# One state-space layer: the scan woven into the z projection, both directions in one masked product

### Which function is being tuned?

```python
SSM_INNER, SSM_HEADS, SSM_HEAD_DIM, SSM_GROUPS, SSM_STATE, SSM_CHUNK = 2048, 32, 64, 4, 128, 128

def ssd_scan(x, dt, a, bm, cm, h0):
    ...
    xd = (x * dt[..., None]).reshape(b, nc, L, g, r, p)
    da = (dt * a).reshape(b, nc, L, g, r).transpose(0, 3, 4, 1, 2)
    a_cs = jnp.cumsum(da, axis=-1)
    seg = jnp.where(lower, a_cs[..., :, None] - a_cs[..., None, :], -jnp.inf)
    decay_in = jnp.exp(seg)
    cb = jnp.einsum("bclgn,bcsgn->bgcls", cc, bc)
    y_diag = jnp.einsum("bgcls,bgrcls,bcsgrp->bclgrp", cb, decay_in, xd)
    decay_to_end = jnp.exp(a_cs[..., -1:] - a_cs)
    chunk_states = jnp.einsum("bcsgn,bgrcs,bcsgrp->cbgrpn", bc, decay_to_end, xd)
    ...
    y_off = jnp.einsum("bclgn,cbgrpn,bgrcl->bclgrp", cc, h_start, jnp.exp(a_cs))

def ssd_mixer(hx, hc, ...):
    # p = h @ w_in -> z, xbc, dt; xbc = silu(depthwise_conv(xbc)) -> xs, bm, cm; dt = softplus(dt + dt_bias)
    ...
    y_x = d * xx
    for direction in range(2):
        # context first, the latent scan starts from its final state; direction 1 flipped
        y_x = y_x + maybe_flip(yx_d, rev)
    y = y * silu(z); y = rms_norm(y in 4 groups of 512); return y @ w_out
```

### Which lines change?

The input projection's order is B, dt, C, x and then z. The time-step chain runs on VectorE after the sixth chunk's convolution, and the terms that do not need x (the products of B and C, the cumulative sums) follow between the x chunks. A segment product now holds four heads for one chunk of tokens and has a depth of 64 rows: for each direction one product gives log decays for both sides of the diagonal, ScalarE copies one bank, VectorE takes the minimum of the two, and one exponential of 128 x 2048 serves a group. GpSimd makes from the masked B-C products of both directions and the time steps one mix for each group, chunk and half (`mix`), VectorE multiplies it by the decays, and a single set of diagonal products per group serves both directions, against x itself. z is computed token-major, in four quarter-contraction chunks for each group, and the scan steps of that group are placed between them. The norm of y is made token-major with a per-partition scale, and y is turned after it. The out projection runs over the first half of its inputs for all eight tiles, then over the second half; the last group's y is turned after the fifth tile of the first half. VectorE makes `wlo` from the tenth chunk of the input projection on (`C_VEC`).

```diff
-C_VEC = C_OUT1 + 2
+C_VEC = C_IN1 + 9
...
-        zT = arena("zT", [P, ZT, NLAT])
+        T01 = arena("T01", [P, 2, 2, HPG, P])
+        th = over("th", r_h, 0, [P, 2 * KT, T])
+        zx = over("zx", r_ada, 0, [P, 2, HPG, P])
+        segm = over("segm", r_ada, 4 * GW, [P, 4, 4, P])
...
+            for j in range(5, 25):
+                conv(j, j - 1)
+                if j == 5:
+                    tok_out(3)
+                if j >= 10:
+                    tok_out(j - 6)
+                if j == 11:
+                    act.wait_ge(sums_done, 1)
+                    nc.scalar.activation(EX[:, :], bank[6][:, 0:384], ACT.Exp).then_inc(decays, 1)
+                if 17 <= j < 21:
+                    f_copy(0, j - 17)
+                if j == 22:
+                    seg_exp(0)
+            for g in range(GROUPS):
+                zc = C_IN1 + 25 + 4 * g
+                hi(zc + 2)
+                if g:
+                    seg_exp(g)
+                else:
                     tok_out(19)
...
+            def spread_decays(g, c2):
+                gp.wait_ge(ac_ready, 2)
+                if g:
+                    gp.wait_ge(fg_done, 4 * (g - 1) + 2 * c2 + 2)
+                a = acp[:, c2, :].rearrange("p (a n) -> p a n", a=1).broadcast_to([P, HPG, P])
+                i = per_head(pv[:, PV_IDX + g * HPG:PV_IDX + (g + 1) * HPG], P)
+                nc.gpsimd.tensor_tensor(zx[:, c2], a, i, ALU.mult).then_inc(zx_ready, 1)
+            parts = [0]
+            def mix(g, q):
+                c2, h = q // 2, 4 * (q % 2)
+                if g >= 2:
+                    gp.wait_ge(chunk_used, C_IN1 + 25)
+                if parts[0]:
+                    gp.wait_ge(t_ready, parts[0] // 2)
+                dst = mix_of(g, c2, h, 4)
+                for d in range(2):
+                    cb = CBm[:, d, c2, g, :].rearrange("p (a n) -> p a n", a=1).broadcast_to([P, 4, P])
+                    col = 32 * d + g * HPG + h
+                    w = per_head(dt_[:, 2 + c2, col:col + 4], P)
+                    nc.gpsimd.tensor_tensor((ttmp[:, :, :], dst)[d], cb, w, ALU.mult).then_inc(t_part, 1)
+                parts[0] += 2
+                gp.wait_ge(t_part, parts[0])
+                nc.gpsimd.tensor_tensor(dst, dst, ttmp[:, :, :], ALU.add).then_inc(t_ready, 1)
+            def prep_x(g, d):
+                idx = 2 * g + d
+                gp.wait_ge(tok_ready, 8 + 4 * g)
+                if idx:
+                    gp.wait_ge(states, 2 * idx)
+                for n in range(3):
+                    w = dtW[:, 3 * d + n, g * HPG:(g + 1) * HPG]
+                    nc.gpsimd.tensor_tensor(heads(xs_[:, n, :]), x_of(SPANS[3 * d + n][1], g), per_head(w), ALU.mult)\
+                        .then_inc(x_ready, 1)
+            def skip_x(g):
+                if g:
+                    gp.wait_ge(y_turned, 2 * g)
+                dd = per_head(pv[:, PV_D + g * HPG:PV_D + (g + 1) * HPG])
+                for c2 in range(2):
+                    nc.gpsimd.tensor_tensor(heads(sqb[:, c2, :]), x_of(2 + c2, g), dd, ALU.mult).then_inc(xd_ready, 1)
...
+            for c in range(C_IN1, C_VEC):
                 lo(c)
-            gp.wait_ge(tok_ready, 20)
+            gp.wait_ge(cbm_ready, 4)
+            gp.wait_ge(dt_chain, 17)
+            mix(0, 0)
+            mix(0, 1)
+            spread_decays(0, 0)
+            spread_decays(0, 1)
+            mix(0, 2)
+            mix(0, 3)
             gp.wait_ge(dtw_ready, 1)
-            gp.wait_ge(chunk_used, C_OUT1)
-            for q in range(8):
-                prep_x(q)
+            prep_x(0, 0)
+            for q in range(4):
+                mix(1, q)
+            spread_decays(1, 0)
+            spread_decays(1, 1)
+            prep_x(0, 1)
+            skip_x(0)
+            mix(2, 0)
+            mix(2, 1)
+            prep_x(1, 0)
+            spread_decays(2, 0)
+            mix(2, 2)
+            spread_decays(2, 1)
+            mix(2, 3)
+            prep_x(1, 1)
+            mix(3, 0)
+            prep_x(2, 0)
+            spread_decays(3, 0)
+            skip_x(1)
+            spread_decays(3, 1)
+            mix(3, 1)
+            prep_x(2, 1)
+            mix(3, 2)
+            prep_x(3, 0)
+            mix(3, 3)
+            skip_x(2)
+            prep_x(3, 1)
+            skip_x(3)
...
+            def seg_min(g, q):
+                dve.wait_ge(f_copied, 4 * g + q + 1)
+                s = segm[:, q].rearrange("p a n -> p (a n)")
+                vec.tensor_tensor(s, bank[1 if g else 7][:, :], s, ALU.min).then_inc(seg_ready, 1)
+            def decay_mix(g):
+                dve.wait_ge(e_ready, g + 1)
+                for q in range(4):
+                    dve.wait_ge(t_ready, 4 * g + q + 1)
+                    m = mix_of(g, q // 2, 4 * (q % 2), 4)
+                    vec.tensor_tensor(m, segm[:, q], m, ALU.mult).then_inc(m_ready, 1)
...
+            def sum_y(g):
+                dve.wait_ge(toff_ready, 4 * g + 4)
+                for c2 in range(2):
+                    vec.tensor_tensor(scr[:, c2, :], scr[:, c2, :], scr[:, 2 + c2, :], ALU.add).then_inc(y_part, 1)
+                for c2 in range(2):
+                    dve.wait_ge(y_part, 4 * g + c2 + 1)
+                    dve.wait_ge(xd_ready, 2 * g + c2 + 1)
+                    vec.tensor_tensor(sqb[:, c2, :], sqb[:, c2, :], scr[:, c2, :], ALU.add).then_inc(y_part, 1)
+                for c2 in range(2):
+                    dve.wait_ge(y_part, 4 * g + c2 + 3)
+                    dve.wait_ge(ydiag_done, 2 * g + c2 + 1)
+                    vec.tensor_tensor(sqb[:, c2, :], sqb[:, c2, :], bank[6 + c2][:, :], ALU.add).then_inc(y_full, 1)
+                for c2 in range(2):
+                    dve.wait_ge(y_full, 2 * g + c2 + 1)
+                    dve.wait_ge(z_ready, 2 * g + c2 + 1)
+                    vec.tensor_tensor(sqb[:, c2, :], sqb[:, c2, :], zs[:, c2, :], ALU.mult).then_inc(gated, 1)
+            def scale_y(g):
+                dve.wait_ge(y_std, g + 1)
+                vec.reciprocal(yrst[:, 2 * g:2 * g + 2], ystd[:, 2 * g:2 * g + 2]).then_inc(y_rst, 1)
+                dve.wait_ge(y_rst, g + 1)
+                for c2 in range(2):
+                    n = 2 * g + c2
+                    vec.tensor_scalar(sqb[:, c2, :], sqb[:, c2, :], yrst[:, n:n + 1], None, ALU.mult)\
+                        .then_inc(y_scaled, 1)
...
+            conv(5, 4)
+            time_steps()
+            conv(6, 5)
             dve.wait_ge(lo_ready, C_VEC)
+            for j in range(7, 25):
+                lo(C_IN1 + j + 2)
+                conv(j, j - 1)
+                if j == 9:
+                    mask_cb()
+                if j == 11:
+                    log_decays()
+                if j == 12:
+                    weigh_steps()
+                if 18 <= j < 22:
+                    seg_min(0, j - 18)
+            for g in range(GROUPS):
+                zc = C_IN1 + 25 + 4 * g
+                lo(zc + 2)
+                if g:
+                    sum_y(g - 1)
+                    state_next(g, 0)
+                    decay_mix(g)
+                    if g < 3:
+                        seg_min(g + 1, 0)
+                else:
+                    decay_mix(0)
+                    seg_min(1, 0)
+                    state_next(0, 0)
+                lo(zc + 3)
+                carry_out(g, 0)
+                if g:
+                    scale_y(g - 1)
+                if g < 3:
+                    seg_min(g + 1, 1)
+                lo(zc + 4)
+                state_next(g, 1)
+                if g < 3:
+                    seg_min(g + 1, 2)
+                lo(zc + 5)
+                if g:
+                    split_y(g - 1)
+                carry_out(g, 1)
+                if g < 3:
+                    seg_min(g + 1, 3)
             lo(C_OUT1 + 2)
             lo(C_OUT1 + 3)
...
+            sum_y(3)
+            scale_y(3)
             clear_sum(3)
-
-            def scale_y(g):
-                dve.wait_ge(y_back, g + 1)
-                for k in range(4 * g, 4 * g + 4):
-                    last = vec.scalar_tensor_tensor(out=zT[:, k, :], in0=zT[:, k, :],
-                                                    scalar=pv[:, PV_YG + k:PV_YG + k + 1],
-                                                    in1=bank[2 + g][:, 0:NLAT], op0=ALU.mult, op1=ALU.mult)
-                last.then_inc(y_full, 1)
-
-            def split_y(g):
-                dve.wait_ge(y_hi, g + 1)
-                vec.tensor_tensor(ylo[:, 4 * g:4 * g + 4, :], zT[:, 4 * g:4 * g + 4, :],
-                                  yhi[:, 4 * g:4 * g + 4, :].bitcast(F32), ALU.subtract).then_inc(y_lo, 1)
-
-            scale_y(0)
-            scale_y(1)
-            split_y(0)
-            dve.wait_ge(y_std, 4)
-            vec.reciprocal(yrst[:, 6:8], ystd[:, 6:8]).then_inc(y_rst, 1)
-            dve.wait_ge(y_rst, 2)
-            spread(scr[:, 3, 0:NLAT], yrst[:, 6:8]).then_inc(y_bc, 1)
-            scale_y(2)
-            split_y(1)
```

(175 more changed lines are left out.)

565 lines of the change are left out of this document (239 added, 326 removed).

### What does the profiler show before the change?

How to read it: one execution, slowest core, us unless ns; L and a number is a source line. 1 busy time by engine, 2 the same in 40 slices (tenths; PEclk the granted TensorE clock), 3 DMA queues, 4 the chain that set the end, 5 groups by cost and what they waited for, 6 DMA issues and landing times.

```text
span 1280.4 us, 17087 instructions
## 1 busy us (share of the span) xinstructions
PE 1187.3 (93%) x6196; PEld 945.7 (74%) x6196; DVE 744.2 (58%) x1082; ACT 510.0 (40%) x858; POOL 410.8 (32%) x185
## 2 busy tenths in 40 slices
PE   6889889897999999999998999997889898999999
PEld 1468653375788888778886788897556587999999
DVE  1688885557598889844114222244467765655544
ACT  2623433533423222322223445463756434544433
POOL 0243210032465555654442433474744200000000
PEclk9889987898999999999998999997989889999999
DMA  9353441033355555654332232343100035455566
GB/s 367 149 187 132 148 132 50 1 110 121 104 192 183 194 185 177 211 171 164 91 101 66 83 98 83 98 164 100 50 1 1 1 103 161 155 190 181 172 180 176
DMA packets 50874, 167.44 MB, mean 131 GB/s; under 512 B 5248, under 2 KB 6400, under 8 KB 50560
## 3 DMA queue, kind: packets, MB, share of 16 engines
q1 hardware_dynamic: 50816, 166.67, 39.7%
HBM read 165.60 MB, written 1.05 MB: 130 GB/s over the span
## 4 chain that ended last, share of the span: by engine, by line
PE 34%; issue 31%; POOL 18%; DVE 10%; DMA 3%; ACT 2%; POOLq 0%; SPq 0%; DVEq 0%; ACTq 0%
POOL wlo L774 18%; PE bank L1253 17%; DVE junk L828 4%; PE bank L1448 2%; PE bank L1262 2%; PE bank L1243 2%; PE bank L1567 2%; PE bank L1556 1%; PE bank L1275 1%; PE bank L1423 1%; DMA xT<-in_x_in 1%; PE bank L1336 1%; PE bank L1651 1%; PE bank L1603 1%; PE bank L1621 1%
## 5 line engine op out<-in xcount | busy, mean ns | idle before, releaser
L774 POOL TENSOR_TENSOR wlo<-raw,whi 128x1024 fp32r<-128x1024 f32 (+2 forms) x141 | 359.0, 2556 | 544.4 <-ACT whi L465 544.3
L1253 PE MATMUL bank<-hhi,whi 128*128 128x256 f32 (+1 forms) x1128 | 381.1, 338 | 3.1 <-POOL wlo L774 2.4
L1253 PE MATMUL bank<-hlo,whi 128*128 128x256 f32 (+1 forms) x1128 | 377.7, 335 | 0.0
L1253 PE MATMUL bank<-hhi,wlo 128*128 128x256 f32 (+1 forms) x1128 | 376.8, 334 | 0.0
L465 ACT ACTIVATE whi<-raw 128x1024 fp32r<-128x1024 f32 (+2 forms) x231 | 224.8, 980 | 202.1 <-DMA raw<-in_w_fo 91.8
L828 DVE SCALAR_TENSOR_TENSOR junk<-aring,csil 128x1024 f32<-128x1024 f32 x144 | 272.6, 1893 | 21.4 <-DMA aring<-in_ada_t 16.4
L1253 PEld LDWEIGHTS bank<-hhi,whi 128*128 128x128 f32 x1128 | 214.1, 190 | 27.5 <-issue 4.4
L1253 PEld LDWEIGHTS bank<-hhi,wlo 128*128 128x128 f32 x1128 | 212.9, 189 | 24.1
L1253 PEld LDWEIGHTS bank<-hlo,whi 128*128 128x128 f32 x1128 | 212.9, 189 | 22.2
L807 DVE TENSOR_TENSOR wlo<-raw,whi 128x1024 fp32r<-128x1024 f32 (+2 forms) x90 | 100.4, 1117 | 88.0 <-ACT whi L465 87.9
L1253 PE MATMUL bank<-ahi,whi 128*128 128x512 f32 (+1 forms) x352 | 118.9, 338 | 1.3 <-DVE scr L920 1.3
(11 more groups left out here) (191 smaller groups left out, 1457.7 us busy)
## 6 DMA issues: line engine op xcount, KB each, us to landing
raw<-in_w_fi SPq DMA_DIRECT2D x88, 512.0 KB, 3.7
aring<-in_ada_t SPq DMA_DIRECT2D x80, 512.0 KB, 3.8
raw<-in_w_in SPq DMA_DIRECT2D x55, 512.0 KB, 3.8
raw<-in_w_out SPq DMA_DIRECT2D x24, 512.0 KB, 4.3
raw<-in_w_fo SPq DMA_DIRECT2D x32, 384.0 KB, 3.1
raw<-in_w_fo SPq DMA_DIRECT2D x32, 320.0 KB, 3.0
ada<-in_ada_w SPq DMA_DIRECT2D x4, 2048.0 KB, 16.4
xT<-in_x_in SPq DMA_DIRECT2D x1, 2048.0 KB, 17.8
```

Source lines behind the costliest of these rows:

```text
L774: nc.gpsimd.tensor_tensor(wlo[:, s, 0:w], raw[:, s, 0:w], whi[:, s, 0:w].bitcast(F32), ALU.subtract).then_inc(lo_ready, 1)
L1253: ins = mm(dst, w[:, s, j * P:(j + 1) * P], xx[:, k0_ + j], start=first and j == 0 and o == 0, stop=last and j == n - 1 and o == 2)
```

### How fast was the old version?

| | |
|---|---|
| time, median of 3 runs | 1277.91 us (1277.8 to 1280.22) |
| the profiled execution's span | 1280.4 us |
| PE busy | 1187.3 us (93%) |
| DVE busy | 744.2 us (58%) |
| ACT busy | 510.0 us (40%) |
| POOL busy | 410.8 us (32%) |
| HBM read | 165.60 MB, 130 GB/s over the span |

### Did it help?

Run time went down by 1.1%.

The changed kernel takes 1266.13 us (1259.9 to 1267.02, four runs) against 1278.74 us before (four runs). The ratio on record is 0.9893, with a 95% interval of 0.9875 to 0.9911: faster by 1.1%, clear of the noise, and 12.6 us between the medians (their plain quotient is 0.9901). Where a change is called faster only from 2% on, this one counts as the same. 1248 us was predicted, with a range up to 1266; the median lies 0.13 us above that range. The profiled execution's span went from 1280.4 to 1264.2 us.

A forecast was written before the change was run, and what follows sets the result against it. PE's own work was taken to nearly bound three stretches of 242 us; 188 us of it would remain, 24 us of stalls, turning and clock were taken back, so about 30 us gain and 1248 us, range 1226 to 1266.

The forecast's parts named there:

- three stretches of 242 us: C and z chunks 73 us, scan 125, out projection 44; PE's own work nearly bounds all three.
- 188 us: PE work left in C and z, scan and out projection, against 242 us; not all 54 us expected as gain.
- 24 us of stalls and slower clock: Taken back from the gain: time steps 8 us, woven stage 10, turning the last group's y 2, clock 4.
- the smaller diagonal work: Scan: 128 instructions of diagonal products where there were 256, 14 us left; the half that goes is 14 us.
- the sum: C and z, scan, out projection: 188 us of PE work against 242, 24 us taken back, gain about 30 us.
- the chain of time steps: Ahead of the seventh convolution: seventeen dependent DVE operations, one 1.95 us beside POOL; PE runs out of free banks, some 8 us.
- segment products: PE's remaining work: 64 instructions for segments at 0.44 us each (1.77 us for four).
- stalls in the woven stage: Woven z and scan: DVE has about 100 us of work, POOL some 80 us; stalls given 10 us.
- the clock: Scan: granted clock of 0.9 may stay for a part of it, 0 to 10 us, 4 in the sum.
- The strongest way to the other side: Woven stage goes at DVE's pace: 15 us per group over PE's, 60 us, 1284 us; slower given 0.05.

### Why was the prediction right in direction and wrong in size?

The changed kernel took 1266.13 us, 12.6 us less than before, where 1248 us and about 30 us of gain were forecast. What single edits gave is told here by their ratios to the kernel before, which differ from the plain differences of the times by up to 1.7 us.

**Direction.** Faster was given 0.93, and it is faster, though by 1.1% only. The reason given was that three stretches of 242 us (C and z, the scan, the out projection) are nearly bound by TensorE, and that the joint masks and the weaving leave it 188 us, to which 24 us of stalls and slower clock were added.

**What makes it faster.** TensorE has less to do and fewer gaps to do it in: its busy time fell by 29.3 us. From the first C product to the last of the out projection C, z, scan and out projection took 254.4 us before (825.5 to 1079.9). Now z, scan and out projection take 186.8 (877.1 to 1063.9), since C and the first group's segments have moved ahead; but the stretch ahead of z grew from 95.9 us (729.6 to 825.5) to 145.9 (731.2 to 877.1). With the diagonal products done twice, so as many as before the change, the kernel took 1270.67 us: that costs 6.1 us by the ratio, 10.7 us in the woven stage of the profiled run, for 13.8 us of work. So the smaller diagonal work is a real part of the gain, but not one for one; the rest, the ones-column sums and closed gaps, was not tested one by one.

**The frame of the sum.** The 242 us were read between round marks that left out two of the C chunks and the last 5 us of the out projection, while the 188 us price all of that work. Set against the whole 254 us the same sum gives a gain of some 42 us and about 1236 us, an estimate from these numbers. So the miss in the mechanism is some 12 us larger than the times show.

**The main cause of the miss: a hold that the sum did not have.** This is the step that failed: the sum let the x projection run at TensorE's pace but for the chain of time steps, with 8 us, and put the release of the new segment products at nothing. In fact VectorE took the minimum of the first group's segments behind the next chunk's convolution, and that chunk had to be finished first, so TensorE stood three times, 8.1 us, and ran on at a lower clock behind two of them. With the minimum moved ahead of the convolution alone the kernel took 1252.51 us, 12.7 us less. By an estimate from the rows the whole stretch ahead of z lost about 28 us: of its 145.9 us some 118 are the x chunks at their pace before, four C chunks at 2.83 us with their turns, 5.5 us of B-C products and sums and 4.2 us of segments. TensorE was idle in 17.0 of the 28; the waits not tested there by taking them out are one of 3.0 us for a low half from GpSimd and the smaller ones behind ScalarE. Nothing in the trace of before shows this; the diff does, if one asks of each new product which other engine must release its bank and what that engine has queued ahead.

**The second cause: the turns of the groups, priced by a total.** Ten microseconds were given to stalls in the woven stage, from VectorE's total work of about 100 us (measured 101.8), and 4 more to the clock. But the stage waits where VectorE's work is bunched: eight operations of y's sum and gating, then the state, ahead of TensorE's next carried product. TensorE waited 12.9 us for the state and 3.7 for the minimum. Those with both operands in SBUF took about 1.35 us in the mean in place of 0.69, beside a busy GpSimd. With the mix narrowed to 8 columns in groups 2 and 3 the sums ran at 0.7 us, the wait for the state fell to 3.2 us and the kernel took 1249.27 us, 15.3 us less than the changed one; the gating product, beside which GpSimd still weighed x, stayed slow. Merely putting six of the eight operations behind the state moved the wait to the next thing that VectorE owed: the kernel took 1258.19 us, about 4 us of it in its own stretch. So the stage lost more than the 14 us it was given, yet it hardly adds to the miss: from the first z product to the last of the out projection it took 186.8 us, and the sum's share for this is about 181 us (an estimate: 212 less C, the first group's segments, the early sums and the time steps), because segment products were priced too high. The strongest way to the other side named in the prediction, the woven stage at VectorE's pace, was thus the right mechanism; at 60 us it was priced far too high.

**The clock.** It was put at 4 us in the sum. Two of the three holds ahead of z were followed by products at the lower clock (chunks at 7.83 and 6.69 us for 5.6), the third was not (5.79 us, granted clock 1.00), and this is why undoing 8.1 us of waits gave 12.7. The Trainium skill, page "TensorE: Matmul & The Clock Gate", section "HAM oscillation — how this bites in real kernels", tells of a kernel whose TensorE waits for data between bursts and starts each burst at the lower clock. The trace agrees in kind, not for every wait: the granted clock was 0.71 over the 13 us of the first turn of a group, 0.54 in the next 3 us, and 1.00 after that.

**The chain of time steps.** It was given 8 us of stall; TensorE's wait there was 6.0 us. But most of its operations took 0.43 us, not the 1.95 us read beside a busy GpSimd (three took 1.0 to 2.0), and the wait was worth nothing: with the chain moved four chunks back the wait went, one of 2.9 us came, and the kernel took 1266.34 us, ratio 0.9908 against 0.9893. In the trace other products then ran at the lower clock (0.59 over 15 us in place of 0.89); that this is the reason was not tested. The term was sized by a wait, and a wait is not a gain.

**A term too high.** Segment products were priced at 0.44 us an instruction, 28 us for 64. With a depth of 64 rows, and the two directions in different halves of the rows, four instructions took 1.06 us at full clock and not 1.77, so 17 us in all. Without these 11 us, which nobody foresaw, the time would have come out further above the forecast; that is luck.

**Do the causes add up?** Both losses taken out at once give 1238.23 us, 26.7 us less, against 28.0 for the sum of the two alone. The kernel would then be 40 us faster than before, near the 42 us that the sum gives in its whole frame, so TensorE's work with the stalls that were foreseen was estimated well enough; these two losses between engines were not. The second of them was taken out by leaving work out, so 1238 us is a measure and not a version to be had.

### What carries over to other kernels?

When work of other engines is woven into a stream of TensorE products, walk each new product's release back through the queue of the engine that gives it: the position in an in-order queue counts, not that engine's total load. Price VectorE's operations on two SBUF tensors at their rate beside a busy GpSimd, and put such bunches where TensorE doesn't wait for them. Take old and new time between the same products, not between round marks. And measure a wait by taking it away: one of 8.1 us was worth 12.7, one of 6.0 was worth nothing.

### What did the runs show of the hardware?

- A VectorE sum of two SBUF tensors, 128x512, took 1386 ns in the mean (up to 1.9 us each beside GpSimd's mix, 0.65 where none ran) and 702 ns when the mix was narrowed; one with an operand in PSUM took 675 and 676 ns. The Trainium skill, page "SBUF — State Buffer", section "SBUF: two separate sides", says that an operation with two SBUF inputs contends with GpSimd's reads for a shared port and that the loser waits for it whole. The trace agrees in that such operations were slow only beside GpSimd's work, and the form with a PSUM operand was not slowed at all.
- Two float32 products of 64 rows each, in different halves of the rows and into different banks, took 1.06 us together (four instructions), where products of 128 rows took 1.77 us for four in the kernel before. The Trainium skill, page "TensorE: Matmul & The Clock Gate", section "Packing small matmuls — row/col tiling", says that small products placed in different parts of the array run side by side; the trace agrees: at 898.36 us two of the four instructions, 0.69 us each, are together over in 0.70 us, and the whole is shorter by a factor of 1.7.
- The same code with the same waits ran at granted clocks of 0.95 in one profiled run and 0.85 in another (822 to 856 us, with the mix narrowed only later, and in the changed kernel), and came out 3.1 us apart; runs of the changed kernel lie 7 us apart. What decides this was not found.
